# Weight loads of a two-block transformer kernel: one transfer for 128 partitions, or two for 64 each

### What is the reference?

```python
# first block
mod = silu(c) @ w_ada + b_ada            # six rows of 2048: shift, scale, gate, twice
h = rmsnorm(x, pre_mix_norm) * (1 + sc_m) + sh_m
proj = h @ w_in                          # then two recurrent mixers
x = x + gt_m * rmsnorm(mixed @ w_out, post_mix_norm)
h = rmsnorm(x, pre_ffn_norm) * (1 + sc_f) + sh_f
x = x + gt_f * rmsnorm(square(relu(h @ w_ff1)) @ w_ff2, post_ffn_norm)
# second block
x = x + hybrid_mixer(rms_norm(x, norm_mix), w_in_2, ..., w_out_2)
x = x + memory_cross_attention(rms_norm(x, norm_cross), mem_n, w_cq, w_ckv, w_co)
x = x + conv_ffn(rms_norm(x, norm_ffn), w_up, conv_w, conv_b, w_down)
out = rms_norm(x, norm_final)
```

### Which lines change?

Every load of the ring is issued as two transfers, one for partitions 0 to 63 and one for 64 to 127, one after the other on the same queue and with the same semaphore. Each adds 16 when it has landed, so all waits on these semaphores count 32 for a load instead of 16.

```diff
-                sp.dma_start(dst, src).then_inc(S(f"weights_in{n % RAWN}"), 16)
+                for p in (slice(0, 64), slice(64, 128)):
+                    sp.dma_start(dst[p], src[p]).then_inc(S(f"weights_in{n % RAWN}"), 16)
                 n += 1
...
-                sp.dma_start(RAW[:, n % RAWN, :, :].rearrange("p j n -> p (j n)"),
-                             a["w_ada"][kt * 128:kt * 128 + 128, comp * D:comp * D + D]).then_inc(
-                                 S(f"weights_in{n % RAWN}"), 16)
+                for p0 in (0, 64):
+                    sp.dma_start(RAW[p0:p0 + 64, n % RAWN, :, :].rearrange("p j n -> p (j n)"),
+                                 a["w_ada"][kt * 128 + p0:kt * 128 + p0 + 64, comp * D:comp * D + D]).then_inc(
+                                     S(f"weights_in{n % RAWN}"), 16)
...
-                act.wait_ge(S(f"weights_in{n % RAWN}"), val(16 * (n // RAWN + 1), 16 * (c.dn // RAWN), i))
+                act.wait_ge(S(f"weights_in{n % RAWN}"), val(32 * (n // RAWN + 1), 32 * (c.dn // RAWN), i))
```

More of the change, by code:

```diff
@@ L349, in dve_chunk @@
                     m = n + 1
-                    dve.wait_ge(S(f"weights_in{m % RAWN}"), val(16 * (m // RAWN + 1), 16 * (c.dn // RAWN), i))
+                    dve.wait_ge(S(f"weights_in{m % RAWN}"), val(32 * (m // RAWN + 1), 32 * (c.dn // RAWN), i))
                     for j in range(2):
@@ L604, in dve_start @@
                 comp, kt = divmod(n, KT)
-                dve.wait_ge(S(f"weights_in{n % RAWN}"), 16 * (n // RAWN + 1))
+                dve.wait_ge(S(f"weights_in{n % RAWN}"), 32 * (n // RAWN + 1))
                 ada_step(dve, MODA[:, comp, :], RAW[:, n % RAWN, :, :].rearrange("p j n -> p (j n)"), kt, n if kt else None)
@@ L1115, in ada_mix @@
                 m = MIX_LOAD + kt
-                dve.wait_ge(S(f"weights_in{m % RAWN}"), 16 * (m // RAWN + 1))
+                dve.wait_ge(S(f"weights_in{m % RAWN}"), 32 * (m // RAWN + 1))
                 ada_step(dve, MOD[:, 2, :], RAW[:, m % RAWN, :, :].rearrange("p j n -> p (j n)"), kt, ADA_IN + kt)
```

### What did one profiled run look like?

One profiled execution on the slowest core, in us unless ns is written; L12 is line 12 of the kernel. 1 busy time (PEld: TensorE's weight loads), 2 busy tenths in 40 slices (PEclk: granted clock), 3 DMA queues, 4 the chain that ended last, 5 costly groups with the idle time before them and its releaser, 6 DMA issues.

```text
span 3032.0 us, 32738 instructions
## 1 busy us (share of the span) xinstructions
PE 2685.3 (89%) x12601; PEld 2214.3 (73%) x12601; DVE 1855.7 (61%) x2095; ACT 1232.3 (41%) x1505; POOL 58.8 (2%) x92
## 2 busy tenths in 40 slices
PE   2299998576969999999997999998989999999985
PEld 1188886576858888888875877776768888888874
DVE  6878765866575555555575456567455565656454
ACT  0244445342444434444433444444544434344342
POOL 2000000000010000000000000000000000000000
PEclk9999999978989999999998999998999999999998
DMA  9677886014755555555573534443435555455451
GB/s 343 281 265 262 291 290 222 28 69 152 256 199 195 187 186 188 186 194 181 206 265 118 187 111 143 142 160 139 166 134 185 192 169 197 170 200 180 151 170 68
DMA packets 142026, 563.26 MB, mean 186 GB/s; under 512 B 9512, under 2 KB 13719, under 8 KB 133600
## 3 DMA queue, kind: packets, MB, share of 16 engines
q1 hardware_dynamic: 137216, 537.95, 51.1%
q0 software_dynamic: 4704, 23.86, 2.2%
HBM read 557.32 MB, written 4.46 MB: 185 GB/s over the span
## 4 chain that ended last, share of the span: by engine, by line
PE 72%; DVE 13%; issue 8%; ACT 4%; DMA 2%; POOL 1%; DVEq 0%; ACTq 0%; POOLq 0%
PE banks L386 22%; PE banks L388 22%; PE banks L387 22%; ACT weights_high L332 3%; DVE weights_low L343 2%; DMA raw_weights<-in_w_ada 2%; PE banks L444 2%; DVE mod_in L362 1%; DVE x_rows L429 1%; DVE modulation L2152 1%; DVE lhs_low L457 1%; POOL small L531 1%; DVE proj L810 1%; DVE proj L794 0%; DVE modulation L2150 0%
## 5 line engine op out<-in xcount | busy, mean ns | idle before, releaser
L343 DVE TENSOR_TENSOR weights_low<-raw_weights,weights_high 128x1024 fp32r<-128x1024 f32 (+2 forms) x862 | 1019.4, 1189 | 955.8 <-ACT weights_high L332 953.1
L332 ACT ACTIVATE weights_high<-raw_weights 128x1024 fp32r<-128x1024 f32 (+2 forms) x862 | 882.8, 1030 | 1127.2 <-PE banks L388 1073.1
L386 PE MATMUL banks<-weights_high,lhs_high 128*128 128x512 f32 (+1 forms) x2304 | 911.7, 396 | 33.0 <-DVE weights_low L343 15.6
L388 PE MATMUL banks<-weights_high,lhs_low 128*128 128x512 f32 (+1 forms) x2304 | 898.2, 390 | 0.0
L387 PE MATMUL banks<-weights_low,lhs_high 128*128 128x512 f32 (+1 forms) x2304 | 897.2, 389 | 0.0
L386 PEld LDWEIGHTS banks<-weights_high,lhs_high 128*128 128x128 f32 x2304 | 435.2, 189 | 124.7 <-DVE weights_low L343 14.2
L388 PEld LDWEIGHTS banks<-weights_high,lhs_low 128*128 128x128 f32 x2304 | 434.8, 189 | 89.8
L387 PEld LDWEIGHTS banks<-weights_low,lhs_high 128*128 128x128 f32 x2304 | 435.4, 189 | 83.9
L386 PE MATMUL banks<-weights_high,hid_high 128*128 128x512 f32 x856 | 337.4, 394 | 19.4 <-DVE hid_low L2129 9.8
L387 PE MATMUL banks<-weights_low,hid_high 128*128 128x512 f32 x856 | 335.4, 392 | 0.0
L388 PE MATMUL banks<-weights_high,hid_low 128*128 128x512 f32 x856 | 335.3, 392 | 0.0
(11 more groups left out here) (387 smaller groups left out, 2049.0 us busy)
## 6 DMA issues: line engine op xcount, KB each, us to landing
raw_weights<-in_w_ff SPq DMA_DIRECT2D x128, 1024.0 KB, 4.9
raw_weights<-in_w_in SPq DMA_DIRECT2D x112, 1024.0 KB, 5.4
raw_weights<-in_w_ada SPq DMA_DIRECT2D x96, 1024.0 KB, 5.1
raw_weights<-in_w_up SPq DMA_DIRECT2D x80, 1024.0 KB, 4.8
raw_weights<-in_w_down SPq DMA_DIRECT2D x42, 1024.0 KB, 5.1
raw_weights<-in_w_out SPq DMA_DIRECT2D x32, 1024.0 KB, 5.0
raw_weights<-in_w_ckv SPq DMA_DIRECT2D x8, 1024.0 KB, 5.0
raw_weights<-in_w_up SPq DMA_DIRECT2D x16, 384.0 KB, 3.3
```

The lines of the kernel that those rows point to most:

```text
L332: act.activation(WHI[:, u % SPN, 0:c.width], RAW[:, n % RAWN, k % 2, 0:c.width], ACT.Copy).then_inc(S("high_made"), 1)
L343: dve.tensor_tensor(WLO[:, u % SPN, 0:c.width], RAW[:, n % RAWN, k % 2, 0:c.width], WHI[:, u % SPN, 0:c.width].bitcast(F32), ALU.subtract) ...
L386: nc.tensor.matmul(o, x, hi, start=(k == 0), stop=False)
L388: mm = nc.tensor.matmul(o, y, hi, start=False, stop=(k == c.kn - 1))
```

### How fast was the old version?

| | before |
|---|---|
| time, median of 3 runs | 3037.05 us (3035.87 to 3039.27) |
| profiled execution: time, span | 3033.75 us, 3032.0 us |
| TensorE busy | 2685.3 us, 89% of the span |
| VectorE busy | 1855.7 us, 61% |
| ScalarE busy | 1232.3 us, 41% |
| mean granted clock of TensorE | 0.964 of full speed |
| moved by the queue of weight loads | 537.95 MB, its packets 51.1% of 16 transfer engines' span |
| in the chain that ended last | PE 72%, DVE 13%, issue 8%, ACT 4%, DMA 2% |

### What was expected?

Transfers were taken to bound the kernel from 36 to 115 us, TensorE from 150 us on to 490 us. Slower loads add +34 and +13, sum +47: 3084 us, range 3031 to 3190.

### Did it help?

Run time went up by 5.2%.

The kernel became slower: 3206.49 us (median, 3169.84 to 3217.74) against 3036.46 us (3034.15 to 3039.27) on the same chip, a ratio of 1.0523 with a 95% interval of 1.045 to 1.0595. The ratio compares fast runs alone: it leaves out the highest, 3217.74 us, which lies over 1.5% above the fastest, and takes in a further one of 3198.46 us, so it is not quite that of the two medians. The runs also spread more: 48 us from lowest to highest (42 without the highest), where those of before spread by 5.

What follows compares the result with a forecast made beforehand.

Steps and rivals of the forecast that it cites:

- 34 in the opening: From 36 to 115 us, at 271 GB/s 32.1 MB need 118 instead of 79 us, less some 5 us: +34.
- 13 in the w_in stage: From 150 to 310 us 266 GB/s still fit; from 310 to 490 us 52.2 MB need 193 us: +13.
- case of a full halving: If the load rate halves fully, three stretches would cost +79, +50 and +77 us, giving 3243 us.
- The compute and the bytes stay the same, nothing on the path gets shorter.: Whole kernel: bytes, buffers and compute stay the same, and nothing on the path becomes shorter; faster got 0.07.
- The added issue costs next to nothing.: On SyncE, 0.33 us more per load; it has room, waiting 93.7 us for buffers: at most a few microseconds.
- The path into the on-chip memory costs time.: For the split loads, the path into on-chip memory was the expected cost in time; slower got 0.58.
- A load takes 1.5 times as long, the middle between full and half rate, that is 271 GB/s.: Assumed for the split loads: the middle between full and half rate, so 406 becomes 271 GB/s.
- Later stages need 166 GB/s, which still fits: Behind 490 us: 166 GB/s still fit, so nothing was added there.
- The other side: the same time, at 0.35.: Whole kernel: the time stays the same, given a chance of 0.35.

### Why was the prediction right in its direction and wrong in its size?

The main cause: cut into lower and upper 64 partitions, the loads ran at 225 to 236 GB/s through the first long matrix product (with w_in) although the transfer engines were full, where whole loads had given the 277 GB/s that TensorE asked for there and 406 GB/s in the opening. Wherever the kernel asked for more than it got, TensorE, and in the opening VectorE, waited for weights. The destination sets this: of two kernels that read the same rows in the same transfers of 64 partitions, the one that wrote them to even and odd partitions took 3035.1 us, the one that wrote them to lower and upper ones 3191.4 us.

From 200 to 480 us loads in quarters of 32 ran at 225 GB/s and loads in halves at 230, both at full transfer engines (shares 1.01 and 1.03), and loads by even and odd partitions at 277 with a share of 0.81. Shorter stretches with loads to lower and upper halves reached 303 and 369 GB/s.

The forecast added 47 us: 34 in the opening, 13 in the w_in stage and nothing later. The profiled execution was 136 us longer, of the 170 us between the medians: 18.8 in the opening, 66.1 in the w_in stage and 51.2 later. The forecast's own case of a full halving, 3243 us, lies nearer to the measured 3206, but by luck: it put 206 us into the opening and the w_in stage, where 85 were measured, and nothing behind them.

- **The compute and the bytes stay the same, nothing on the path gets shorter.** Right: VectorE's busy time went from 1855.7 to 1857.5 us, the weight queue's bytes from 537.95 to 537.99 MB.
- **The added issue costs next to nothing.** Right, though its size was not foreseen: a half took 0.6 us to issue instead of the forecast's 0.33. Transfers to even and odd partitions took as long to issue, and that kernel lost nothing.
- **The path into the on-chip memory costs time.** Borne out in that the destination sets the price: with the same rows in the same transfers, 3035.1 us into even and odd partitions and 3191.4 us into lower and upper ones.
- **A load takes 1.5 times as long, the middle between full and half rate, that is 271 GB/s.** This was the author's assumption, and it is the step that failed, by its size: no run shows a factor of 1.5, or that 203 and 406 GB/s bound the rate of such loads. Through the w_in stage the rate was 230 GB/s, nearer to half (203) than to the middle. The w_in stage was forecast at +13 us, none of it before 310 us, and took 66.1 us more. An estimate from the two rates gives the same: 277 over 230 is 1.20, and some 340 us of stage (150 to 490 us) times 0.20 is 68 us.
- **Later stages need 166 GB/s, which still fits: nothing was added for them.** This term failed too: 51 us of the 136 arose behind the w_in stage, 38.9 of them in the w_ff stage (the feed-forward products of the first block). The mean over 2542 us hid bursts at both ends of that stage, where 45 us had moved 283 GB/s and 120 us had moved 262. Where the demand was steady at 185 GB/s, the slower loads cost nothing.
- **The opening would cost +34 us.** It cost 18.8 us in the profiled execution, but this is no steady price: two other kernels that write lower and upper partitions, one from even and odd rows and one in quarters of 32, lost 43.0 and 59.7 us there, at 270 and 247 GB/s from 36 to 115 us. In the profiled execution of the change the rate did reach the middle and more, 332 GB/s; and 9 of its 18.8 us came earlier. The first multiplication by the modulation weights started at 33.1 instead of 24.1 us, because a small input ahead of it in the chain of work, `in_conv_b`, landed 10.6 instead of 1.9 us after its issue.
- **The other side: the same time, at 0.35.** It did not happen in the stage that mattered, where the rate was 230 GB/s, but it is not empty. The profiled run of the change moved 369 GB/s from 60 to 115 us, and the kernel that filled lower and upper halves from even and odd rows climbed from 223 to 303 GB/s within one stage. What the transfers did differently then, no run shows.

Open remain the other 34 us between the profiled execution and the median, for which no trace was taken, and what makes the rate climb in some stretches. A slower opening would fit both the 34 us and the wider spread of the times, since the opening is where the three kernels with lower and upper halves differed most; for the change itself it is not shown. Not tested is whether the two halves run faster when they are issued on two queues.

### What carries over to other kernels?

Split a load along its free axis, or by even and odd partitions, if it must be split: both cost nothing here (3035.1 us each), while cuts at partition 64 or 32 cost 5 to 6%. Before judging a slower transfer, compare its ceiling with the demand of each stage and of the bursts in it, not with the mean over the kernel. Here the ceiling showed as a share of the transfer engines of 1.03 at a rate that stayed at 225 to 236 GB/s, where before it followed the demand from 152 to 369; and a pair of runs that differ in the destination alone (3035.14 and 3191.43 us) showed that the destination was behind it.

### What did the runs show of the hardware that was not expected?

- The issue time of a load depends on its shape in an odd way: a whole load of w_in took a median of 368 ns on SyncE's queue, 64 partitions of it 599 ns (605 for even and odd ones), and half of its free axis with all partitions 333 ns. The runs do not tell why.
- With the same transfers to lower and upper halves, the rate is not one number: 230 GB/s from 200 to 480 us, in the first long matrix product, 369 from 60 to 115 us of the opening, and 303 at the end of that 200 to 480 us stretch when the rows were even and odd ones. Over the opening from 36 to 115 us it was 332, 270 and 247 GB/s in three kernels that write lower and upper partitions. The runs do not tell why.
